# A weight stream in rows of 4,096 bytes in place of 8,192, on eight cores

## The chip, the cores and the metric

The kernel runs on 8 cores of one Trainium2 chip, each with its own program and its own copy of the weights. The cores don't talk to each other. The time is the device time in microseconds (us) of the slowest core, taken as the median over several runs; below 0.2% (about 2.3 us here) a difference can't be told from none.

## The reference

One layer of a diffusion backbone on 512 tokens of width 2048, with a 256-token context that only feeds the states of the recurrent branch:

```python
mod = silu_c @ w_ada[l] + b_ada[l]                      # 2048 x 12288
u = _modulate(_rms_norm(x, norm1_g[l]), sh1, sc1)
xa, ya, xb, xc, gl = jnp.split(u @ w_in[l], [...], axis=-1)
lru_out = ((h_f + h_b) * jax.nn.gelu(ya)) @ w_lru_out
merged = g_lru * lru_out + g_pool * pool_out + g_four * four_out
x = x + g1 * (merged @ w_out)
gate, up = jnp.split(u2 @ w_ffn_in, 2, axis=-1)
x = x + g2 * ((jax.nn.silu(gate) * up) @ w_ffn_out)
return _rms_norm(x, norm_f_g)
```

Everything is float32. What matters here is that every weight is read once and used for few rows: a core owns 64 of the 512 tokens.

## The kernel before, in words

Every core reads all weights from HBM, some 355 MB, in one fixed order (`ORDER`, made by `stream_order`, line 94), and computes with each piece as it comes. A piece is called an entry. There are 316 large entries of 128 partitions x 2048 floats (`ENTRY`, one megabyte; a partition's row is 8,192 bytes) and 52 small ones of 128 x 512 floats (`SMALL`, a quarter of a megabyte; rows of 2,048 bytes). On the host each entry is laid out as one contiguous block, `stream[n]` or `small[n]`.

Three kinds of entries are used by different engines:

- `panel` entries go to TensorE (line 611): four slices of 512 columns are multiplied with the core's 64 tokens. After the last entry of a panel, ScalarE copies the bank out (line 779) and TensorE turns it (line 649).
- `ada_v` entries go to VectorE (line 973), one instruction over all 2048 columns each.
- `wide` entries (small) go through ScalarE (line 766), VectorE (line 965) and TensorE (lines 635 to 638), for all 768 tokens.

In time: first the modulation panels (`ADA`), then a mixture of all three kinds (the string `MIX`), in which the recurrent branch's chain of VectorE, ScalarE and TensorE work runs, then only panels (`TAIL`, `OUT`, `FFN`, `DOWN`).

SBUF holds 7 slots of one entry each (`RING`), the last of which is cut in four for small entries while these last; once the activations of the wide part are dead, 9 late slots are added, so that there are 16. `slots` (line 153) gives each entry its slot, the how-many-eth user of this slot it is (`count`), and the entries that must have been used before.

The sync engine's queue (SP) issues all these transfers in the order of `ORDER` (lines 541 to 564): for each entry it waits until the slot's last users are done, and then issues one transfer, which adds 16 to the slot's semaphore when it has landed. The user waits in `has_landed` (line 519) for 16 times `count`. The inputs `prm`, `c_row`, `x_all`, `x_own`, `const` are issued on the same queue, among the first entries; the gate weights (8 x 256 KB) come by ScalarE's own queue.

`plan` (line 259) orders the engines' tasks at build time from estimated costs; it takes an entry's time to land from its width and knows nothing of the number of transfers, so the order of work is the same in both kernels.

Of the kernel before, what the change touches and what calls it, by code (L numbers as in the profile page):

```python
# [48 lines left out]
RING = 7  # L49
ENTRY = 2048  # L50
SMALL = 512
HI_RING = 4

LATE_INPUT, LATE_LRU, LATE_VECTOR = 6, 2, 1
# [60 lines left out]
def width(entry):  # L115

    if entry[0] == "wide" or (entry[0] == "panel" and PANELS[entry[1]][0] == "pool"):
        return SMALL
    return ENTRY
# [33 lines left out]
def slots():  # L153

    short = [n for n, e in enumerate(ORDER) if width(e) == SMALL]

    left = ([("wide", GROUPS + HEADS - 1, 3)] * LATE_INPUT + [("panel", PANEL_AT["out", 0], 0)] * LATE_LRU
            + [("ada_v", G2, KT - 1)] * LATE_VECTOR)  # L160
    last = [-1] * (RING * ENTRY // SMALL)
    for e in left:
        last += [ORDER.index(e)] * (ENTRY // SMALL)
    count, placed = {}, {}
    for n, e in enumerate(ORDER):
        w = width(e)
        if w == SMALL:
            choice = [((RING - 1) * ENTRY + i * SMALL, w) for i in range(ENTRY // SMALL)]
        elif n <= short[-1]:
# [85 lines left out]
def plan():  # L255
# [26 lines left out]
    for s, entry in enumerate(ORDER):  # L282
# [6 lines left out]
        for eng in ("act", "dve", "pe"):  # L289
# [12 lines left out]
            if kind == "wide":  # L302
                if eng == "act":
                    free = unit_used[u - HI_RING] if u >= HI_RING else 0
                    clock["act"] = max(clock["act"], landed, free) + T_HIGH
# [74 lines left out]
def build(nc, stream, small, gate_weights, x_all_in, x_own_in, prm_in, c_row_in, const_in, out):  # L380
    with ExitStack() as stack:
# [8 lines left out]
        def place(name, base, shape, dt=F32, off=0):  # L390
            return nc.alloc_sbuf_tensor_at(name, [P, *shape], dt, offset=base + off)

        def new(name, shape, dt=F32):
            return place(name, region(4 * int(np.prod(shape))), shape, dt)
# [4 lines left out]
        w_lo = place("w_lo", raw_at, [RING * ENTRY], F32R)  # L399
        w_hi = new("w_hi", [HI_RING, SMALL], F32R)  # L400

# [89 lines left out]
        def sem(name):  # L491
            return stack.enter_context(nc.semaphore(name))

        landed = {slot: sem(f"landed_{slot[0]}_{slot[1]}") for slot in sorted({slot for slot, _, _ in SLOT.values()})}
# [23 lines left out]

        def has_landed(eng, entry):
            slot, count, _ = SLOT[entry]  # L520
            eng.wait_ge(landed[slot], 16 * count)

        def raw(entry, first, n):

            here = SLOT[entry][0][0]
            if here < RING * ENTRY:
                return w_raw[:, here + first:here + first + n]
            return late[here // ENTRY - RING][:, first:first + n]

        def lows(entry, first, n):  # L530

            here = SLOT[entry][0][0]
            return w_lo[:, here + first:here + first + n]
# [3 lines left out]
        @block.sync  # L537
        def _(sp):
            sp.dma_start(prm[:, :], prm_in).then_inc(prm_landed, 16)
            sp.dma_start(c_row[0:1, :], c_row_in).then_inc(c_row_landed, 16)  # L540
            nbig = nsmall = 0
            for n, entry in enumerate(ORDER):
                if n in X_STEPS:
                    q = X_STEPS[n]
                    sp.dma_start(x_all[:, 4 * q:4 * q + 4, :], x_all_in[:, 4 * q:4 * q + 4, :]).then_inc(x_landed[q], 16)
                if n == 2:
                    sp.dma_start(x_own[:, :, :], x_own_in).then_inc(own_landed, 16)
                    sp.dma_start(const[:, :], const_in[:, 0:C_COUNT]).then_inc(const_landed, 16)
                    sp.dma_start(counts_flat[:, :], const_in[:, C_COUNT:NCONST]).then_inc(const_landed, 16)
                slot, _, before = SLOT[entry]  # L550
                for last in before:

                    if last[0] == "panel":
                        sp.wait_ge(panel_used, PANEL_BEFORE[last] + 1)
                    elif last[0] == "ada_v":
                        sp.wait_ge(ada_v_done, VEC_BEFORE[last] + 1)
                    else:
                        sp.wait_ge(wide_used, WIDE_BEFORE[last] + 1)
                if width(entry) == SMALL:
                    sp.dma_start(raw(entry, 0, SMALL), small[nsmall]).then_inc(landed[slot], 16)  # L560
                    nsmall += 1
                else:
                    sp.dma_start(raw(entry, 0, ENTRY), stream[nbig]).then_inc(landed[slot], 16)
                    nbig += 1
            for n, half in enumerate((slice(0, KT // 2), slice(KT // 2, KT))):

                sp.wait_ge(result_ready, n + 1)
                sp.dma_start(out[:, half, :], result[:, half, :]).then_inc(out_stored, 16)
            sp.wait_ge(out_stored, 32)

        @block.tensor
        def _(pe):
# [19 lines left out]
            def panel(entry):  # L592

                _, p, c = entry
                what, j, n = PANELS[p]
                last_k = {"pool": 0, "four": GROUPS - 1, "lru": HEADS - 1, "down": HT - 1}.get(what, KT - 1)
                if c == 0 and p >= 2:

                    pe.wait_ge(evacuated, p - 1)
                has_landed(pe, entry)  # L600
                for i in range(width(entry) // PW):
                    k = c * KC + i
                    rows, ready = stationary(p, k)
                    if i == 0:

                        pe.wait_ge(*ready)
                    if what == "pool":
                        ins = pe.matmul(bank[:, p % 2, :], rows, raw(entry, 0, PW), start=True, stop=True)
                    else:
                        half = slice(k % 2 * OWN, k % 2 * OWN + OWN)  # L610
                        ins = pe.matmul(bank[half, p % 2, :], rows, raw(entry, i * PW, PW), start=k < 2, stop=k >= last_k - 1)  # L611
                ins.then_inc(panel_used, 1)

            def wide(entry):
# [12 lines left out]
                for i in range(4):  # L627
                    k = 4 * q + i

                    pe.wait_ge(u_lo_done, k + 1)  # L630
                    high = w_hi[:, u % HI_RING, i * P:i * P + P]
                    low = lows(entry, i * P, P)
# [123 lines left out]
        def _(act):  # L756
            link = Chain(act, act_chain).link

            def high(entry):

                u = WIDE_BEFORE[entry]
                has_landed(act, entry)
                if u >= HI_RING:

                    act.wait_ge(wide_used, u - HI_RING + 1)
                act.activation(w_hi[:, u % HI_RING, :], raw(entry, 0, SMALL), ACT.Copy).then_inc(hi_done, 1)  # L766

# [190 lines left out]
        def _(dve):  # L958
# [8 lines left out]
            def ada_v(entry):  # L967

                _, a, t = entry
                has_landed(dve, entry)  # L970
                dve.wait_ge(c_row_ready, 1)
                src = raw(entry, 0, D)
                dve.scalar_tensor_tensor(src, src, 1.0, c_row[:, :], ALU.mult, ALU.mult, accum_out=mod2[:, a - G1, t:t + 1]).then_inc(ada_v_done, 1)  # L973
# [335 lines left out]
```

## Time and profile before

| | |
|---|---|
| median of 3 runs | 1135.43 us (1134.59 to 1136.75) |
| the profiled execution's own time | 1136.52 us |
| its span, from the first to the last instruction of the slowest core | 1134.7 us |
| bytes read from HBM by a core | 354.63 MB |
| mean rate over the span | 314 GB/s |

The profile is that of the slowest core. Its first part gives the busy time of each engine, its second the span in 40 slices (busy tenths, granted TensorE clock, share of the 16 DMA engines, GB/s), its third the DMA queues (q1 is SP's) with their packets and the time these took as a share of 16 engines. A packet is one row of one partition, or the four bytes by which a DMA engine reports to a semaphore. The fourth part follows the chain of work that ended last, the sixth lists transfers with the median time from issue to landing.

### The profile page before, as it was taken

How to read it: one execution, taken by the hardware profiler on the slowest of the kernel's cores; microseconds unless marked ns; L12 is line 12 of the kernel's file. 1: busy time of each engine (PE TensorE's matmuls, PEld its weight loads, DVE VectorE, ACT ScalarE, POOL GpSimd, SP SyncE). 2: the span in 40 equal slices, each digit the busy share in tenths (PEclk: the TensorE clock that was granted, in tenths of full speed). 3: DMA queues.
4: the chain of work that ended last, by engine and by line, in shares of the span. 5: the costliest groups of instructions: out<-in, count | busy, mean ns of one | idle time of the engine just before them, and what ended most of it. 6: DMA issues, size and time to landing. Idle time of an engine off the chain costs nothing.

```text
span 1134.7 us, 9878 instructions; the slowest of 8 cores (1116.2 to 1134.7 us)
## 1 busy us (share of the span) xinstructions
PE 890.3 (78%) x3896; PEld 440.2 (39%) x3896; DVE 390.8 (34%) x544; ACT 285.8 (25%) x439; POOL 0.2 (0%) x4
## 2 busy tenths in 40 slices
PE   4898779898888977568897308989999777666676
PEld 1343236666665646245542103433334222212222
DVE  1032387636787857367861240120000000000001
ACT  3230163111436540735740351011000000000000
POOL 0000000000000000000000000000000000000000
PEclk9899869898899997878899659778889999999999
DMA  9999999999989897739979948999999999999996
GB/s 295 330 317 314 342 323 335 314 338 328 334 279 340 281 301 274 264 137 320 357 259 336 346 202 292 334 337 327 331 347 342 328 343 346 332 343 341 337 347 250
DMA packets 55631, 355.81 MB, mean 314 GB/s; under 512 B 6177, under 2 KB 6433, under 8 KB 14625
## 3 DMA queue, kind: packets, MB, share of 16 engines
q1 hardware_dynamic: 54434, 353.08, 91.8%
q10 hardware_dynamic: 1152, 2.10, 0.6%
q8 instruction: 32, 0.52, 0.2%
q14 instruction: 13, 0.11, 0.0%
HBM read 354.63 MB, written 0.52 MB: 313 GB/s over the span
## 4 chain that ended last, share of the span: by engine, by line
PE 43%; DMA 40%; DVE 9%; issue 4%; ACT 2%; SPq 1%; DVEq 0%; ACTq 0%
PE bank L611 23%; DMA w_raw<-in_stream 23%; DMA late_raw<-in_stream 14%; PE bank L635 4%; PE bank L649 4%; PE bank L636 4%; PE bank L638 4%; DMA w_raw<-in_small 3%; DVE w_raw L973 2%; PE bank L684 2%; PE bank L685 1%; DVE lb L1084 1%; DVE lb L1077 1%; PE bank L716 1%; DVE lb L1075 1%
## 5 line engine op out<-in xcount | busy, mean ns | idle before, releaser
L779 ACT ACTIVATE turned<-bank 128x512 f32<-128x512 f32 x65 | 38.7, 596 | 540.9 <-PE bank L611 460.4
L973 DVE SCALAR_TENSOR_TENSOR w_raw<-w_raw,c_row 128x2048 f32<-128x2048 f32 x64 | 145.7, 2288 | 78.6 <-DMA w_raw<-in_stream 78.4
L635 PE MATMUL bank<-u_hi,w_hi 128*128 128x512 f32 x320 | 122.6, 383 | 62.1 <-issue 24.8
L611 PE MATMUL bank<-w_raw,own_u 128*64 128x512 f32 x424 | 106.4, 635 | 13.3 <-DMA w_raw<-in_stream 9.1
L611 PE MATMUL bank<-late_raw,v_f 128*64 128x512 f32 x384 | 99.0, 654 | 20.7 <-DMA late_raw<-in_stream 10.5
L636 PE MATMUL bank<-u_lo,w_hi 128*128 128x512 f32 x320 | 112.2, 367 | 0.0
L635 PEld LDWEIGHTS bank<-u_hi,w_hi 128*128 128x128 f32 x320 | 64.8, 203 | 98.0 <-issue 66.6
L638 PE MATMUL bank<-u_hi,w_lo 128*128 128x512 f32 x320 | 95.9, 366 | 0.0
L611 PE MATMUL bank<-w_raw,v_f 128*64 128x512 f32 x320 | 84.1, 663 | 11.2 <-DMA w_raw<-in_stream 8.2
L649 PEld LDWEIGHTS bank<-const,turned 128*128 128x128 f32 x520 | 67.9, 203 | 55.0 <-issue 54.4
L611 PE MATMUL bank<-w_raw,c_cols 128*64 128x512 f32 x256 | 69.3, 681 | 23.4 <-DMA w_raw<-in_stream 20.8
L1020 DVE TENSOR_TENSOR hid<-silu_f,bank 128x256 f32<-128x256 f32 x11 | 4.6, 421 | 230.3 <-PE bank L649 230.3
L649 PE MATMUL bank<-const,turned 128*128 128x64 f32 x520 | 75.4, 291 | 5.4 <-DVE t_gate L1005 3.2
L611 PE MATMUL bank<-late_raw,hid 128*64 128x512 f32 x208 | 51.9, 621 | 22.9 <-DMA late_raw<-in_stream 20.3
L766 ACT ACTIVATE w_hi<-w_raw 128x512 fp32r<-128x512 f32 x48 | 30.0, 627 | 152.4 <-DMA w_raw<-in_small 152.4
L636 PEld LDWEIGHTS bank<-u_lo,w_hi 128*128 128x128 f32 x320 | 64.9, 203 | 8.8
L611 PEld LDWEIGHTS bank<-late_raw,v_f 128*64 128x64 f32 x384 | 28.3, 147 | 83.6 <-issue 57.5
L638 PEld LDWEIGHTS bank<-u_hi,w_lo 128*128 128x128 f32 x320 | 55.3, 203 | 3.1
L611 PEld LDWEIGHTS bank<-w_raw,own_u 128*64 128x64 f32 x424 | 28.5, 143 | 68.1 <-issue 53.5
L611 PE MATMUL bank<-w_raw,hid 128*64 128x512 f32 x144 | 34.9, 605 | 15.6 <-DMA w_raw<-in_stream 14.0
L982 DVE SCALAR_TENSOR_TENSOR x<-bank,mod,x 128x64 f32<-128x64 f32 x16 | 3.4, 277 | 125.3 <-PE bank L649 125.3
L611 PEld LDWEIGHTS bank<-w_raw,v_f 128*64 128x64 f32 x320 | 23.2, 148 | 57.8 <-issue 39.9
(154 smaller groups left out, 811.6 us busy)
## 6 DMA issues: line engine op xcount, KB each, us to landing
w_raw<-in_stream SPq DMA_DIRECT2D x221, 1024.0 KB, 16.0
late_raw<-in_stream SPq DMA_DIRECT2D x95, 1024.0 KB, 31.9
w_raw<-in_small SPq DMA_DIRECT2D x52, 256.0 KB, 12.8
x_all<-in_x_all SPq DMA_DIRECT2D x4, 1536.0 KB, 23.2
gate_w<-in_gate_weights ACTq DMA_DIRECT2D x8, 256.0 KB, 8.2
x_own<-in_x_own SPq DMA_DIRECT2D x1, 512.0 KB, 20.6
out<-result SPq DMA_DIRECT2D x2, 256.0 KB, 2.1
const<-in_const SPq DMA_DIRECT2D x1, 420.0 KB, 20.5
```

The source lines that it names most:

```text
L611: ins = pe.matmul(bank[half, p % 2, :], rows, raw(entry, i * PW, PW), start=k < 2, stop=k >= last_k - 1)
L635: pe.matmul(bank[:, b, 0:z - a], high, u_hi[:, k, a:z], start=k == 0, stop=False)
L636: pe.matmul(bank[:, b, 0:z - a], high, u_lo[:, k, a:z], start=False, stop=False)
L638: ins = pe.matmul(bank[:, b, 0:z - a], low, u_hi[:, k, a:z], start=False, stop=k == KT - 1)
L649: ins = pe.matmul(cols[:, t, :], turned[:, p % 2, t * P:t * P + P], pair, start=True, stop=True)
L684: pe.matmul(bank[:, 6 + g, :], weights, xcv(h)[:, 0:T], start=True, stop=True)
L685: ins = pe.matmul(bank[:, 3, g * TC:g * TC + TC], weights, xcv(h)[:, T:TALL], start=True, stop=True)
L716: pe.matmul(bank[:, 4, :], ones[:, :], squares[:, k % SQUARES, 0:T], start=k == 0, stop=k == KT - 1)
L766: act.activation(w_hi[:, u % HI_RING, :], raw(entry, 0, SMALL), ACT.Copy).then_inc(hi_done, 1)
L779: act.activation(turned[:, p % 2, :], bank[:, p % 2, :], ACT.Copy).then_inc(evacuated, 1)
L973: dve.scalar_tensor_tensor(src, src, 1.0, c_row[:, :], ALU.mult, ALU.mult, accum_out=mod2[:, a - G1, t:t + 1]).then_inc(ada_v_done, 1)
L1075: dve.scalar_tensor_tensor(lb[:, d, :], lb[:, d, :], 1.0, xcv(h)[:, :], ALU.add, ALU.mult)
```

## The change

SP brings a large entry by two transfers, each of all 128 partitions but only 1024 of the 2048 columns, one after the other on the same queue and into the same slot. Both add 16 to the slot's semaphore, so a user waits for 32 per large entry. A small entry is as before (512 // 1024 is 0, and `or 1` makes it one).

```diff
@@ -49,6 +49,7 @@
 RING = 7
 ENTRY = 2048
 SMALL = 512
+PIECE = 1024
 HI_RING = 4
@@ -518,7 +519,7 @@
         def has_landed(eng, entry):
             slot, count, _ = SLOT[entry]
-            eng.wait_ge(landed[slot], 16 * count)
+            eng.wait_ge(landed[slot], 16 * count * (width(entry) // PIECE or 1))
@@ -560,7 +561,8 @@
                     nsmall += 1
                 else:
-                    sp.dma_start(raw(entry, 0, ENTRY), stream[nbig]).then_inc(landed[slot], 16)
+                    for first in range(0, ENTRY, PIECE):
+                        sp.dma_start(raw(entry, first, PIECE), stream[nbig, :, first:first + PIECE]).then_inc(landed[slot], 16)
                     nbig += 1
```

The data in HBM stay where they are: a transfer's rows are now 4,096 bytes long and start 8,192 bytes apart.

## Rows read from the trace of the kernel before

**Rows 1.** Spans and granted clocks of the slowest core and of the two dies.

```profile
core 6: 1134.7 us, clock 0.895
...
die 0 (median of its cores): 1126.4 us, clock 0.905
die 1 (median of its cores): 1123.6 us, clock 0.912
```

**Rows 2.** The page: chain that ended last, by engine.

```profile
PE 43%; DMA 40%; DVE 9%; issue 4%; ACT 2%; SPq 1%; DVEq 0%; ACTq 0%
```

**Rows 3.** Core 6 by stretches: busy PE, PEld, DVE, ACT, POOL; clock, DMA share, GB/s.

```profile
0.00:100.00 100.00, 81.43 (x302) 34.00 (x304) 20.02 (x40) 25.44 (x33) 0.20 (x4) 0.93 0.96 310
100.00:300.00 200.00, 165.94 (x722) 102.07 (x718) 115.56 (x148) 49.70 (x84) 0.00 (x0) 0.88 0.99 331
300.00:400.00 100.00, 92.09 (x466) 64.66 (x465) 82.54 (x104) 55.83 (x79) 0.00 (x0) 0.98 0.91 304
400.00:500.00 100.00, 62.42 (x288) 41.12 (x288) 58.96 (x71) 34.17 (x47) 0.00 (x0) 0.81 0.72 247
500.00:600.00 100.00, 89.92 (x412) 51.76 (x410) 64.86 (x82) 57.88 (x89) 0.00 (x0) 0.93 0.90 302
600.00:700.00 100.00, 47.67 (x196) 18.39 (x194) 25.04 (x30) 31.20 (x50) 0.00 (x0) 0.78 0.82 289
700.00:1100.00 400.00, 327.04 (x1412) 119.53 (x1408) 19.40 (x58) 28.33 (x52) 0.00 (x0) 0.91 1.00 338
```

**Rows 4.** DMA view, 920 to 1090 us, large entries alone: packets, MB, time's share.

```profile
q1 hardware_dynamic: 7924, 57.72, 99.6%
```

**Rows 5.** DMA view, 1102 to 1118 us: large entries alone, the neighbour done.

```profile
q1 hardware_dynamic: 907, 6.62, 100.6%
```

**Rows 6.** Core 7 by stretches, around the end of its weight stream.

```profile
1090.00:1100.00 10.00, 6.17 (x26) 1.65 (x28) 0.00 (x0) 0.00 (x0) 0.00 (x0) 1.00 1.00 353
1100.00:1110.00 10.00, 6.53 (x32) 2.22 (x28) 0.60 (x4) 0.60 (x1) 0.00 (x0) 1.00 0.35 125
```

**Rows 7.** DMA view, 1131 to 1135 us: the output's rows of 2,048 bytes alone.

```profile
q1 hardware_dynamic: 288, 0.52, 35.2%
```

**Rows 8.** DMA view, 100 to 300 us: large and small entries mixed.

```profile
DMA packets 11786, 66.25 MB, mean 331 GB/s; under 512 B 1306, under 2 KB 1306, under 8 KB 4506
...
q1 hardware_dynamic: 11776, 66.11, 98.8%
```

**Rows 9.** DMA view, 12 to 20 us: large entries and the 12,288-byte rows of x_all.

```profile
DMA packets 277, 2.57 MB, mean 321 GB/s; under 512 B 27, under 2 KB 27, under 8 KB 27
...
q1 hardware_dynamic: 277, 2.57, 99.3%
```

**Rows 10.** The queue SP, first 40 us: start, time, line, transfer, count.

```profile
0.73 0.39 SPq L539 DMA_DIRECT2D prm<-in_prm  x1
...
6.76 0.72 SPq L563 DMA_DIRECT2D w_raw<-in_stream  x1
7.53 4.39 SPq L545 DMA_DIRECT2D x_all<-in_x_all  x1
11.96 26.51 SPq L563 DMA_DIRECT2D w_raw<-in_stream  x7
```

**Rows 11.** The queue SP, 860 to 900 us.

```profile
859.76 16.76 SPq L563 DMA_DIRECT2D late_raw<-in_stream  x6
```

**Rows 12.** The queue SP where it isn't held back, at 502 us.

```profile
501.76 0.33 SPq L563 DMA_DIRECT2D w_raw<-in_stream  x1
```

**Rows 13.** DMA issues: count, KB each, median us from issue to landing.

```profile
w_raw<-in_stream SPq DMA_DIRECT2D x221, 1024.0 KB, 16.0
late_raw<-in_stream SPq DMA_DIRECT2D x95, 1024.0 KB, 31.9
```

**Rows 14.** The page: all DMA packets of the core, by size.

```profile
DMA packets 55631, 355.81 MB, mean 314 GB/s; under 512 B 6177, under 2 KB 6433, under 8 KB 14625
```

## Prediction, before the changed kernel was run

> **What bounds the kernel now.** I begin with the cores: core 6 ends last, at 1134.7 us, and no die stands out in clock [rows 1]. The profiled execution's own time is 1136.5, so 1.8 us lie around the span, and it stands 1.1 us above the median of 1135.4; the sum is made against 1136.5 and then lowered by 1.1. The chain that ended last is shared by TensorE (43%) and transfers (40%) [rows 2], so next I ask stage by stage which of them has no slack. The stretches [rows 3] show it: from 0 to 300 us and from 700 to 1100 us the 16 DMA engines are busy 96 to 100% of the time, at 310 to 338 GB/s, while between 300 and 700 their share is 0.72 to 0.91 and the chain of the recurrent branch sets the pace. So 700 us of the span move at the speed of the DMA engines, and in them a slower row is a longer kernel.
>
> What does a row cost there? Between 920 and 1090 us only large entries move [rows 4]. 57.72 MB are 7,046 rows of 8,192 bytes; they took 99.6% of 16 x 170 us, or 2,709 us: **384.5 ns a row**, its share of the semaphore's packets included. Between 1102 and 1118 us the same rows took 100.6% of 256 us for 808 rows: **318.7 ns** [rows 5]. What changed between the two is the neighbour: core 7's stream falls from 353 to 125 GB/s after 1100 us of its own span [rows 6] (that the two cores began together is my inference). So of a row's 384.5 ns some 66 are waiting for a memory that two cores share. The Trainium skill's "HBM Reference", section Specifications, has two cores share one HBM stack; the two rates agree with that.
>
> **The change, part by part.**
>
> *Removed and added.* 316 transfers of 8 rows per DMA engine become 632 of 8 rows, each row half as long: per engine 316 x 8 = 2,528 rows more and 316 semaphore packets more. Bytes, order, slots and instructions of the compute engines stay.
>
> *Price of one more row.* The trace has no stream of 4,096-byte rows, so I bound it. From unshared rows: the output's 0.52 MB, 256 rows of 2,048 bytes, took 35.2% of 64 us, 88 ns each with their semaphores [rows 7]; four are 352 ns against 318.7 for the same bytes in one row, so three more rows cost 33 ns, 11.1 each. (These are writes to HBM, the other direction.) From shared rows: between 100 and 300 us, q1 took 98.8% of 3,200 us for 66.11 MB, of which 4,506 - 1,306 = 3,200 rows have 2,048 bytes and the other 7,270 have 8,192 [rows 8]. With 384.5 ns for the latter, 366 us are left, 114.5 ns per small row, 458 per 8,192 bytes: three more rows cost 73.5 ns, **24.5 each**. That is the upper end. The lower end is zero, or below (second rival): while a row waits 66 ns for memory, 11 ns of an engine's own work may fit into the wait.
>
> *Where it counts.* Large entries that move in the full stretches: 129 from 700 to 1100 us (338 GB/s x 400 us), 57 from 100 to 300 (7,270 rows by 128), and some 22 in the first 100 (31.0 MB less 7.5 of other inputs): 208. The other 108 fall where the engines idle 9 to 28% of the time [rows 3], or after the neighbour has ended; there I cost them at nothing, and what covers them is the recurrent chain. If that cover failed, they would add half as much again. At 11.1 ns an entry takes 8 x 11.1 = 89 ns longer, and 208 make **18.5 us**; at 24.5 ns, 196 ns and **40.8 us**.
>
> *SP.* 316 more issues. Where nothing holds it back, one takes 0.33 us [rows 12], 0.35 to 0.72 among the first dozen [rows 10], so two fit easily in the 3.08 us (8 x 384.5 ns) in which an entry moves. But SP is held back: at 7.5 us, behind 12 transfers issued one by one since 0.73 us, the next took 4.39 us and the 7 after that 26.5 [rows 10]; from 860 us on 6 took 16.8 us, the pace of the data [rows 11]. By the landing times (31.9 us in the late part [rows 13], over 3.08) some ten to twelve transfers wait in line. If that limit counts transfers, the line now holds half the bytes, 5 to 6 entries, still 16 us of work. What is queued behind the held issue is the next entry's wait for its slot and then its transfer; since the line is full when SP is held, no DMA engine idles. Cost: zero.
>
> *The wait.* TensorE, ScalarE and VectorE wait for both halves, so nothing starts earlier; where the line is empty the second half is issued 0.4 us after the first, which moves for 1.5 us. Cost: zero, at most some tenths of a us at a few places.
>
> *Sum.* Between 0 and 18.5 us for rows at the unshared price, by how much of it fits into the waiting. The 2,048-byte rows speak for nothing fitting in, the 66 ns of waiting for all of it; I take half: 9.2 us. 1136.5 + 9.2 = 1145.7, less 1.1: **1145 us**, +0.8%. As a case of its own: 1138 to 1160.
>
> **The rivals.**
>
> *All of it fits into the waiting.* For: the pair of cores would take 2 x 414 GB/s and gets 2 x 340, so the memory and not the engine would set the pace, and an engine that asks a little later only waits a little less. Against: if that held strictly, the 2,048-byte rows between 100 and 300 us could not have lowered the rate from 338 to 331 with the engines 99% busy [rows 3]. Time: 1135, 1133 to 1138.
>
> *Shorter rows wait less (faster).* Between 12 and 20 us the line holds rows of 12,288 and 8,192 bytes [rows 9]: 277 packets less 27 of semaphores are 250 rows, 2.57 MB, so 127 of the first and 123 of the second, in 99.3% of 128 us. With 384.5 ns for the second, the first take 628 ns, 419 per 8,192 bytes: 34.5 more than 8,192-byte rows, although there are fewer rows to pay for. If long rows stand in each other's way in the memory, going from 8,192 to 4,096 may save as much again, or nothing. It decides once the waiting per 8,192 bytes falls by more than 11.1 of its 66 ns; at the full 34.5 the kernel gains 23.4 x 8 x 208 = 39 us (1096), at half of that net gain 19 us: **1116**. Against: the 12,288-byte rows also lie 49,152 bytes apart in HBM, so their distance and not their length may cost, and the new rows lie apart too.
>
> The Trainium skill's "DMA: Bandwidth & Descriptors", section iDMA fabric, has a measurement for this rival: load streams from SP, 1 MiB per transfer in 4 KiB rows, one on each core of a pair, got about 702 GB/s in total. That is 351 per core against the 340 of 8,192-byte rows here [rows 4]; an estimate from that page is 3% less time over the 208 entries, some 20 us. No run here shows it yet.
>
> *A price for each transfer (much slower).* If what slowed the rate between 100 and 300 us is a price of a small transfer and not of its rows, it is the same 196 ns on every added transfer: 1136.5 + 40.8 - 1.1 = **1176**. For: 26 small transfers in that stretch, the only thing that sets it apart in the DMA view. Against: other engines are busier in that stretch, too.
>
> The same page, section Rules for kernel authors, speaks against the change: at least 1 MiB per transfer, and its section on the anatomy of one transfer puts a fixed 2 us on each. By that, 316 more would add 632 us if nothing overlapped. The trace disagrees with so high a price: an entry moves in 3.08 us with ten waiting in line.
>
> *The rows are cut already.* If the DMA engines cut 8,192-byte rows themselves, little would change. Against: 55,631 - 14,625 = 41,006 packets have 8 KB or more, and 316 x 128 = 40,448 rows of large entries are among them [rows 14]. Time: 1135.
>
> **How the numbers follow.** Partly hidden, 1145: 0.39. All hidden, 1135: 0.19. Rows cut already: 0.02. Shorter rows wait less, 1116: 0.32. A price for each transfer, 1176: 0.08. So faster by over 0.2% (2.3 us, about what a measurement can tell) 0.32, within it 0.21, slower 0.47. The range reaches from 1110, which leaves out the stronger half of the faster case's prices but not its middle, to 1163, just past the unshared price with the cover lost for some entries; some 0.17 lies outside.
>
> **What would show it.** In the profile after: about 101,100 packets (40,448 rows and 316 x 16 semaphore packets more), and the large entries' rows counted under 8 KB. Between 920 and 1090 us, twice the time of a 4,096-byte row: 384 ns means all hidden, 390 my forecast, 395.6 nothing hidden, 409 a price per transfer, below 383 the faster case. After the neighbour's end, 318.7 should become some 330, whichever case holds. The share of the DMA engines stays near 1.00 from 700 to 1100 us; if it falls, SP or the line has run dry, and I was wrong about the queue. Between 300 and 700 us the end of each stretch should hardly move by itself; if the loss sits there, the cover was thinner than I took it.

## The result, and the profile after

The kernel with two transfers per entry takes **1193.91 us** (median of 4 runs, 1186.7 to 1200.9) against 1135.01 us (4 runs) of the kernel before beside it: ratio 1.0519, 95% interval 1.0440 to 1.0597, so 59 us slower, outside the range of 1110 to 1163. Its profiled execution took 1188.93 us. Disturbed runs are left out of all ratios, and where the text below quotes a kernel's microseconds beside a ratio, the ratio is the firmer of the two.

The page of the kernel after: packets and SP's queue, the chain by engine, and the transfers with their KB and median us to landing.

```profile
span 1187.1 us, 10194 instructions; the slowest of 8 cores (1161.0 to 1187.1 us)
...
DMA packets 101137, 355.85 MB, mean 300 GB/s; under 512 B 11233, under 2 KB 11489, under 8 KB 100577
...
q1 hardware_dynamic: 99938, 353.10, 90.6%
...
DMA 43%; PE 30%; DVE 11%; SPq 10%; issue 4%; ACT 3%; DVEq 0%; ACTq 0%
...
w_raw<-in_stream SPq DMA_DIRECT2D x442, 512.0 KB, 14.7
late_raw<-in_stream SPq DMA_DIRECT2D x190, 512.0 KB, 15.2
```

The 101,137 packets are the 101,100 foretold, and the large entries' rows are now all under 8 KB: the change does what it says. A transfer lands 15.2 us after its issue where one of twice the size took 31.9 [rows 13]; the bytes in line have halved. SP's own share of the chain has grown from 1% to 10% [rows 2].

Core 6 of the kernel after by stretches (columns as in [rows 3]):

```profile
0.00:100.00 100.00, 75.97 (x267) 32.49 (x267) 17.25 (x36) 24.64 (x32) 0.20 (x4) 0.88 0.92 286
100.00:300.00 200.00, 153.84 (x674) 90.97 (x672) 101.59 (x134) 46.75 (x75) 0.00 (x0) 0.89 0.96 306
...
600.00:700.00 100.00, 60.09 (x233) 23.36 (x231) 31.08 (x43) 33.79 (x47) 0.00 (x0) 0.84 0.94 318
700.00:800.00 100.00, 73.16 (x350) 32.71 (x352) 21.84 (x49) 20.02 (x41) 0.00 (x0) 0.85 0.81 264
800.00:900.00 100.00, 81.97 (x394) 30.16 (x391) 2.11 (x5) 8.41 (x15) 0.00 (x0) 1.00 1.01 332
900.00:1000.00 100.00, 68.91 (x318) 23.62 (x314) 1.68 (x4) 6.31 (x12) 0.00 (x0) 1.00 1.00 330
1000.00:1100.00 100.00, 66.34 (x298) 21.28 (x296) 2.13 (x7) 4.17 (x8) 0.00 (x0) 1.00 1.00 331
```

The late part behaves as a small price per row would have it: 331 GB/s in place of 338, the engines full. The first 300 us do not: 286 and 306 GB/s in place of 310 and 331 [rows 3], and the DMA share is lower, 0.92 and 0.96 in place of 0.96 and 0.99. By 300 us, 89.8 MB have come in place of 97.2 (GB/s times us), 7.4 MB less, which is 22 us of a stream of 338 GB/s. The stretch of share 0.81 from 700 to 800 is the end of the recurrent branch, which lay between 600 and 700 before: everything behind is moved.

Between 920 and 1090 us in the DMA view of the kernel after (packets, MB, share of 16 engines), where [rows 4] answers:

```profile
q1 hardware_dynamic: 15409, 56.12, 100.0%
...
late_raw<-in_stream SPq DMA_DIRECT2D x65, 512.0 KB, 17.9
```

2,720 us of engines over 6,851 times 8,192 bytes are **397.0 ns** per 8,192 bytes, against 384.5: what the prediction gave for "nothing hidden" (395.6), and no more. (All such numbers below are worked out in this way; between 920 and 1080 us they are 384.6 for the kernel before and 397.3 after.)

And from 1157 to 1163 us, when core 7's stream has ended (where [rows 5] answers):

```profile
q1 hardware_dynamic: 690, 2.50, 102.9%
```

98.8 us over 305 times 8,192 bytes are some 324 ns; about 330 were foretold, in place of 318.7. (The window of [rows 5] begins while core 7's last entries still land, at 1105.6 us of core 7's own span. From 1108 to 1118 us core 6 of the kernel before needs 311; the line stands under "I take half".)

Now the early part, 30 to 150 us, as 40 slices of 3 us in GB/s, and the queue's line. The kernel before:

```profile
GB/s 322 335 311 315 339 333 328 344 350 336 350 333 333 355 352 314 243 208 279 270 295 287 306 355 339 358 320 358 341 352 344 325 341 360 355 322 330 341 320 262
...
q1 hardware_dynamic: 5272, 38.82, 97.8%
```

The kernel after, same view and stretch:

```profile
GB/s 362 268 382 292 244 370 407 307 223 289 401 358 272 294 324 221 277 195 292 14 310 205 311 235 194 385 320 337 221 247 380 224 300 365 362 240 313 351 315 298
...
q1 hardware_dynamic: 9150, 35.05, 94.6%
```

Here is what the prediction has no term for. Before, the stream is smooth but for one dip; after, slices of 3 us swing from 194 to 407 GB/s, with a dip to 14, the engines idle 5.4% of the time instead of 2.2%, and 8,192 bytes cost 424.5 ns instead of 396.3. Core 6 is the dearest of the eight cores here in both profiles; the mean of the eight is 412 ns after and 390 before. The late part, with the same transfers, shows none of it.

SP's queue in the late part, from 860 us (start, us):

```profile
858.72 7.99 SPq L565 DMA_DIRECT2D w_raw<-in_stream  x5
866.75 18.73 SPq L565 DMA_DIRECT2D late_raw<-in_stream  x12
```

Twelve issues take 18.73 us, 1.56 each, half the 2.8 of [rows 11]: SP is held at the pace of the data, and the line holds some ten transfers before and after (31.9 us over 3.08 and 15.2 over 1.59), so half the bytes, as the prediction took it. That it doesn't simply count transfers is seen in e3 and e8.

### The profile page after: what moved, and what is told of

The parts are those of the page before. It is cut to its first block, busy times and chain, and to the rows that moved or that the text cites. A ratio compares the mean times of both kernels' runs of the same rounds, so it can differ in the third digit from the quotient of the medians.

```text
span 1187.1 us, 10194 instructions; the slowest of 8 cores (1161.0 to 1187.1 us)
## 1 busy us (share of the span) xinstructions
PE 876.1 (74%) x3896; PEld 434.7 (37%) x3896; DVE 390.9 (33%) x544; ACT 285.8 (24%) x439; POOL 0.2 (0%) x4
## 2 busy tenths in 40 slices
DMA packets 101137, 355.85 MB, mean 300 GB/s; under 512 B 11233, under 2 KB 11489, under 8 KB 100577
## 4 chain that ended last, share of the span: by engine, by line
DMA 43%; PE 30%; DVE 11%; SPq 10%; issue 4%; ACT 3%; DVEq 0%; ACTq 0%
DMA w_raw<-in_stream 21%; DMA late_raw<-in_stream 17%; PE bank L613 15%; SPq L565 9%; DMA w_raw<-in_small 4%; PE bank L637 3%; PE bank L638 3%; PE bank L651 3%; PE bank L640 3%; DVE w_raw L975 3%; PE bank L686 1%; DVE lb L1086 1%; SPq L546 1%; DVE const L1068 1%; PE bank L718 1%
## 5 line engine op out<-in xcount | busy, mean ns | idle before, releaser
L613 PE MATMUL bank<-late_raw,v_f 128*64 128x512 f32 x384 | 93.4, 611 | 42.4 <-DMA late_raw<-in_stream 25.6
L613 PE MATMUL bank<-w_raw,own_u 128*64 128x512 f32 x424 | 104.3, 623 | 16.9 <-DMA w_raw<-in_stream 7.4
L613 PE MATMUL bank<-w_raw,v_f 128*64 128x512 f32 x320 | 77.5, 610 | 21.8 <-DMA w_raw<-in_stream 17.4
L613 PE MATMUL bank<-late_raw,hid 128*64 128x512 f32 x208 | 52.5, 629 | 23.0 <-DMA late_raw<-in_stream 18.9
L613 PEld LDWEIGHTS bank<-late_raw,v_f 128*64 128x64 f32 x384 | 25.6, 138 | 103.8 <-DMA late_raw<-in_stream 43.4
L967 DVE TENSOR_TENSOR w_lo<-w_raw,w_hi 128x512 fp32r<-128x512 f32 x48 | 32.7, 686 | 41.5 <-ACT w_hi L768 41.5
## 6 DMA issues: line engine op xcount, KB each, us to landing
late_raw<-in_stream SPq DMA_DIRECT2D x190, 512.0 KB, 15.2
w_raw<-in_small SPq DMA_DIRECT2D x52, 256.0 KB, 14.4
```

What stands on the lines that cost most here:

```text
L967: dve.tensor_tensor(lows(entry, 0, SMALL), raw(entry, 0, SMALL), w_hi[:, u % HI_RING, :].bitcast(F32), ALU.subtract).then_inc(lo_done, 1)
```

## The experiments

Three theories stood at the start. The first: the rows' length is the price, wherever they lie. The second: their place in HBM is, since a transfer's rows now start 8,192 bytes apart and take only half of each such block. The third: the number of transfers is (issue, semaphores, a line with half the bytes). An expectation states what each gives for its run. Ratios are to the kernel before, run beside it, with 95% intervals. Where a change lays the weights out differently in HBM, the host's copy and the transfer change together. No kernel leaves out any computation.

### Rows, place or transfers

**e1** keeps two transfers of 4,096-byte rows, but each half of an entry is one contiguous block; the diff is against the kernel after.

```diff
-  sp.dma_start(raw(entry, first, PIECE), stream[nbig, :, first:first + PIECE])
+  sp.dma_start(raw(entry, half * PIECE, PIECE), stream[nbig, half])
+  stream = stream.reshape(len(big), P, 2, PIECE).transpose(0, 2, 1, 3)
```

> As the changed kernel, two transfers of 4,096-byte rows for each large entry, but the two halves of an entry lie in HBM one after the other, so that the rows of a transfer follow each other without gaps (4,096 bytes apart and not 8,192). Three theories for the 59 us: A, each added row and its semaphores cost a DMA engine some 11 ns, wherever it lies; B, rows 8,192 bytes apart wait longer for the memory; C, SP's line holds some eleven transfers whatever their size, so half the bytes are in line and SP is held back. A and C: no change, 1190 to 1200. B: the excess of the first 300 us (rows of 400 to 430 ns per 8,192 bytes in place of 385) goes, and only the price of A is left: 1150 to 1160.

Measured: **1.0197** (1.0173 to 1.0222). In the DMA view of this kernel, 30 to 150 us:

```profile
GB/s 269 337 292 345 360 337 333 345 355 322 343 332 318 325 306 355 313 112 281 279 273 325 348 289 350 328 378 315 356 317 358 358 345 332 328 310 268 295 313 348
...
q1 hardware_dynamic: 10128, 38.31, 96.5%
```

396.2 ns per 8,192 bytes (the mean of the eight cores is 397, against 412 after the change and 390 before), and the swings are gone but for one dip. Between 920 and 1080 us it needs 396.3, nearly what the kernel after needs:

```profile
q1 hardware_dynamic: 14622, 53.24, 100.6%
```

With the same number, length and order of transfers, three fifths of the loss vanish with the place of the rows, and the even late stretch has no part in it.

**e3** has the layout of e1, but one transfer per entry, of 256 rows of 4,096 bytes (against the kernel before):

```diff
-  sp.dma_start(raw(entry, 0, ENTRY), stream[nbig])
+  sp.dma_start(raw(entry, 0, ENTRY).rearrange("p (h n) -> p h n", n=PIECE), stream[nbig].rearrange("h p n -> p h n"))
```

> One transfer for each large entry as before, but 16 rows of 4,096 bytes per engine in place of 8 of 8,192: the two halves of an entry lie 524,288 bytes apart in HBM. Rows as in the change, transfers as before. A: 316 x 8 rows at 10 ns in the full stretches, 1150 to 1158. B: rows of one half follow each other without gaps, but two far places are read in turn; if distance as such costs, 1180 or more, if it is the skipped 4,096 bytes, 1150 to 1158. C: if the line counts transfers, 1150 to 1158 by A alone; if it counts rows, again half the bytes in line and 1180 to 1195.

Measured: **1.0149** (1.0127 to 1.0171). This is the price of shorter rows alone: 1.49% of 1131.6 is 16.9 us, or 6.7 ns for each of the 2,528 rows that a DMA engine has more. Its DMA view from 920 to 1080 us:

```profile
q1 hardware_dynamic: 13784, 53.15, 99.2%
```

391.4 ns against 384.6: 6.8 ns for the row more, the same number by another way. Its late transfers land sooner than those of the kernel before, although they are as large:

```profile
late_raw<-in_stream SPq DMA_DIRECT2D x95, 1024.0 KB, 22.7
```

At 3.13 us an entry some 7 transfers wait in line, where it was ten [rows 13]. With twice the rows in each, the line holds fewer, so it counts neither transfers nor bytes alone.

**e2** keeps the rows of 8,192 bytes and makes two transfers of 64 partitions each:

```diff
-  sp.dma_start(raw(entry, 0, ENTRY), stream[nbig]).then_inc(landed[slot], 16)
+  for first in range(0, P, P // 2):
+      sp.dma_start(raw(entry, 0, ENTRY)[first:first + P // 2], stream[nbig, first:first + P // 2]).then_inc(landed[slot], 16)
```

> Two transfers for each large entry as in the change, but cut by partitions: 64 partitions each, rows of 8,192 bytes as in the kernel before. The number of rows is that of before, the number of transfers and semaphore packets that of the change. A: only the 316 semaphore packets more per engine at 9 ns, 1138. B: no distance between rows, 1138. C: if the line counts transfers, the same loss as in the change less the rows' price, 1165 to 1180; if it counts rows, 1138.

Measured: 1454 to 1568 us in five runs; the lowest is 1.28 times the 1131.6 of the kernel before, far outside every theory. The page's packet line:

```profile
DMA packets 60689, 355.85 MB, mean 245 GB/s; under 512 B 11233, under 2 KB 11489, under 8 KB 19681
```

The rows are whole (apart from the semaphores' packets, as many under 8 KB as in [rows 14]), yet the rate falls to 245 GB/s. So this cut has a cost of its own and says nothing of the third theory; e8 takes its place. The Trainium skill's page "SBUF — State Buffer", section "Can I just issue two DMAs to hit both halves?", says that transfers to partitions 0 and 64 serialize, and that the ports in use are picked by a single transfer's span of partitions; the trace of e2 agrees in kind (245 GB/s).

**e8** cuts by even and odd partitions instead, the HBM laid out so that each is contiguous:

```diff
+  for half in range(2):
+      sp.dma_start(raw(entry, 0, ENTRY)[half::2], stream[nbig, half]).then_inc(landed[slot], 16)
```

> Two transfers of 64 partitions with rows of 8,192 bytes, as in the run with 1546 us, but one takes the even partitions and the other the odd ones, each from rows that follow each other in HBM. If that run was slow because a transfer wrote to the lower or the upper half of the partitions alone, this one is fast: semaphores only, 1133 to 1140, and this then is the price of twice the transfers in line (theory C: 1160 or more). If 64 partitions as such are slow, 1400 or more again.

Measured: **1.0044** (1.0020 to 1.0068), 5.0 us: the price of 316 transfers more, with their issues and semaphore packets, 16 ns each. Its line is not the change's:

```profile
late_raw<-in_stream SPq DMA_DIRECT2D x190, 512.0 KB, 26.9
```

At 1.55 us a transfer some 17 wait in line, with four rows per engine in each, and they hold more bytes than the change's line. The line of half the bytes is in e1, which costs 0.48% more than e3, so its price and that of the transfers together are no more than this.

**e6** moves whole rows of 8,192 bytes that lie 16,384 bytes apart, two entries being woven into each other:

```diff
+  sp.dma_start(raw(entry, 0, ENTRY), stream[nbig // 2, :, nbig % 2, :])
```

> The kernel before in transfers and rows (one transfer, 8,192 bytes a row), but two entries that follow each other are woven in HBM, so that a transfer's rows lie 16,384 bytes apart. The run with the halves together put 35 us on the distance of rows. If distance as such costs (every second piece skipped), 1150 to 1170, with rows above 400 ns in the first 150 us and none of the price of short rows. If only the half-and-half use of an 8,192-byte block costs, 1132 to 1136.

Measured: 1.0013 (0.9991 to 1.0035). Lying apart costs nothing by itself.

**e7** is the change, with 4,096 unread bytes behind every row of an entry, so that a transfer's rows start 12,288 bytes apart:

```diff
+  stream = np.concatenate([stream, np.zeros((len(big), P, PIECE), np.float32)], axis=2)
```

> The changed kernel with a gap of 4,096 unused bytes behind each row of HBM, so that the rows of a transfer lie 12,288 bytes apart: still apart, but no longer all in the same half of an 8,192-byte block. If it is the always-equal half that makes rows wait, the loss falls to that of the halves together, 2.0%: about 1154. If distance as such costs, it stays at 5%: 1185 to 1200.

Measured: **1.0179** (1.0152 to 1.0207), 20.3 us against the change's 58.9. Early (30 to 150 us) its line reads

```profile
q1 hardware_dynamic: 10434, 39.22, 98.0%
```

which is 393.0 ns against the change's 424.5 (mean of the eight cores: 395 against 412). The rows are as far apart as the change's or farther; what is different is that they no longer take the same half of each 8,192-byte block. The Trainium skill's "DMA: Bandwidth & Descriptors", section Latency and other measured facts, tells of rows at a pitch of a large power of two (512 KiB to 8 MiB), where the rate at 4 MiB came back when the pitch was padded by 4 KiB, and it calls channels of the HBM that all streams meet at once an inference. e7 agrees in kind, at a pitch of 8,192 bytes.

**e12** tests that reading without a second transfer: e3, with every row in the lower half of an 8,192-byte block, whose upper half is never read.

```diff
+  sp.dma_start(raw(entry, 0, ENTRY).rearrange("p (h n) -> p h n", n=PIECE), stream[nbig, :, :, 0:PIECE].rearrange("h p n -> p h n"))
+  stream = np.concatenate([stream, np.zeros_like(stream)], axis=3)
```

> As the run with one transfer of short rows (1.5% over before), but every 4,096-byte row lies in the lower half of an 8,192-byte block of HBM; the upper halves hold zeros and are never read. In the change the DMA engines read lower and upper halves by turns, and once they are out of step with each other, both kinds are read at a time. Theory: what costs is that all engines read the same half at once, and being out of step relieves it. Then nothing relieves it here, and the loss is there in the late part, too: rows of 8,192 bytes above 430 ns throughout, 1220 us or more. Rival, that gaps between a transfer's rows cost something fixed: as the change's 5%, 1185 to 1195. Rival, that only the row price counts: 1149.

Measured: **1.0473** (1.0424 to 1.0521), 3.2% above e3, where the change is 3.2% above e1. The total is what a fixed price of gaps would give, but gaps as such are free in e6, and in e7 with rows as short as these and gaps twice as long. So the half is the cause, not the number of transfers. But rows this way were expected to be slow all along, and they are not. From 920 to 1080 us:

```profile
q1 hardware_dynamic: 13861, 53.44, 99.0%
```

388.5 ns on this core, 393 in the mean of the eight, where e3 has 391.4 in both. This loss, too, is made early: at 30 to 150 us its engines idle 6.2% of the time and 8,192 bytes cost 404.4 ns (mean of the eight 410, against 393 in e3).

### When the loss is made

**e4** makes the change for the panels from `gate_lru` on (`pieces` is 2 where `SPLIT` holds and 1 elsewhere, and the waits count accordingly); **e5**, with `n < FIRST_TAIL`, for all that is ahead of them.

```diff
-  for first in range(0, ENTRY, PIECE):
+  step = ENTRY // pieces(n, entry)
+  for first in range(0, ENTRY, step):
+  SPLIT = lambda n: n >= FIRST_TAIL
```

> The change for the panels from gate_lru on alone (the last 144 large entries); all entries ahead of them come in one transfer. In the changed kernel's profile the last stage, from about 726 us to the end, takes 461 us against 444 before. A: 144 x 8 rows at 11 ns, 1146 to 1150. B and C: as the profile has it, 17 us more, 1150 to 1154. If the early part's loss is only a late part's wait that shows early, the time is well above 1160.

> The counterpart of the run with the late panels alone: the change for all large entries ahead of gate_lru, one transfer for the later ones. The late part alone cost 1.5%. If the loss is the sum of its parts, 5.2 less 1.5, 3.7%: about 1173. If the early loss is partly won back in a late stage that has more room, less, 1150 to 1165. By the price of rows alone (172 entries, at most 1.4%), 1147.

The counts of entries in these two expectations are swapped: 144 large entries lie early, 172 late. Measured: e4 **1.0152** (1.0128 to 1.0176), e5 **1.0270** (1.0205 to 1.0335). The smaller part of the entries makes nearly two thirds of what the two lose; together they make 4.2 of the 5.2%, within the intervals. e5 stays below the 3.7% of a plain sum, and wins back 3 us between entries 195 and 250 (table).

The landing of the entries shows where, in us later than in the profile of the kernel before (mean of the 8 cores; entries counted from 0; chips differ by a few us, as e6 shows, which is as fast as the kernel before):

| entry | 31 | 90 | 195 | 250 | 367 (last) |
|---|---|---|---|---|---|
| after | 10.8 | 20.3 | 31.2 | 40.5 | 48.3 |
| e12 | 14.4 | 24.5 | 33.7 | 43.3 | 47.6 |
| e1 | 2.2 | 6.3 | 11.2 | 13.1 | 19.8 |
| e3 | 0.7 | 3.9 | 4.0 | 6.5 | 12.0 |
| e6 | -0.3 | 0.4 | -2.4 | -3.4 | -4.8 |
| e4 | -0.3 | -0.1 | -2.0 | 10.2 | 14.4 |
| e5 | 8.8 | 16.7 | 27.1 | 24.0 | 24.7 |

In the kernel before, the five entries land at 132, 270, 564, 753 and 1114 us. The change loses on e1 8.6 us by entry 31, 14 by entry 90, 20 by entry 195, 27 by entry 250, and hardly more: 28.5 at the end. e4 loses its 12 us between entries 195 and 250, where the recurrent branch ends, and 4 in the 117 entries behind. So half of these 28.5 us are lost in the first 270 us, a fifth in the next 294 us, a quarter behind the change of stage, and next to nothing where the stream runs evenly.

There the 16 DMA engines are also served unevenly: from the first engine's landing to the last one's a transfer takes, between 100 and 150 us, 3.6 us after the change against 1.9 in e1 (2.1 before, in transfers of twice the size), and 6.5 in e12. But late it takes 5.8 us after and 10 in e12, at full speed. Being out of step costs nothing late, so I asked whether something hinders the engines early from getting out of step.

**e10** and **e11** run the change and the kernel before with the 7 early slots all along: if the 16 late slots give the engines room, the late part of e10 should become as slow as the early one.

```diff
-LATE_INPUT, LATE_LRU, LATE_VECTOR = 6, 2, 1
+LATE_INPUT, LATE_LRU, LATE_VECTOR = 0, 0, 0
```

> The changed kernel without the nine late slots, so that the late part has seven as the early part. To be read against the kernel before without late slots, in the same call. In the change the engines' landings of one transfer lie 5.8 us apart in the late part, and rows cost what short rows cost anywhere (394 ns); in the early part, with fewer bytes allowed in line, they lie 4 us apart and rows cost 410 to 430. Theory: the slots limit how far engines get out of step, so with seven slots the late rows rise above 400 ns too and the loss against its own control is 6% or more. Rival: the early part is slower for what other engines do there; then the late rows stay at 394 and the loss stays near 5%.

> The kernel before without the nine late slots: the control of the run above. Late rows 384 ns as before; the time grows by what the smaller ring costs at the step from the recurrent branch to the panels alone, some 5 to 20 us, since fewer entries can be fetched ahead there: 1140 to 1155.

Measured: 1.0607 (1.0563 to 1.0652) and 1.0173 (1.0139 to 1.0207); their quotient is 1.043, not more than the change's 1.052, and the late rows of e10 cost 395.6 ns. Slots are not it.

**e13** and **e14** empty the line four times in the late part, in the change and in the kernel before: if it is the start that costs, with all engines in step, every pause should cost the change more.

```diff
+PAUSES = (270, 295, 320, 345)
+                if n in PAUSES:
+                    sp.wait_ge(panel_used, PANEL_BEFORE[ORDER[n - 1]] + 1)
```

> The changed kernel with four pauses in the late part: ahead of the entries 270, 295, 320 and 345 SP waits until TensorE has used the entry before, so that the line runs dry and all DMA engines begin anew together. To be read against the kernel before with the same pauses, in the same call. Theory of the equal half, as the runs left it: it costs while the engines are in step, after each beginning, and stops once the landings of a transfer lie some 6 us apart. Then each pause costs the change some 4 to 8 us more than the kernel before, and the ratio to the control rises from 1.05 to 1.065 or 1.08. Rival: the early part is slow for another cause of that part; then the pauses cost both the same (some 5 us each) and the ratio stays at 1.05.

> The kernel before with the same four pauses, as the control: each pause costs the time from the last row's landing to the next one's, some 4 to 7 us, so 1148 to 1162.

Measured: 1.0611 (1.0538 to 1.0684) and 1.0130 (1.0071 to 1.0189), quotient 1.047: no more than without pauses. Behind a pause the change's 8,192 bytes cost 477 ns in the first 4 us (401 in e14), 404 from 4 to 10 us (386), 363 from 10 to 20 us (371, so less than e14), and 397 from 20 to 40 us (389), which is a price of the rows' kind again. The effect of a start is there, but it is gone in 10 us, and this theory falls by its size.

**e16** lays the large entries in HBM in the opposite order, so that the early ones come from the late ones' place:

```diff
-  stream[nbig, :, first:first + PIECE]
+  stream[len(stream_big) - 1 - nbig, :, first:first + PIECE]
```

> The changed kernel with the large entries laid out in HBM in the opposite order: the first entry read is the last one in memory. In the change the rows of the first 150 us cost 410 to 450 ns per 8,192 bytes and those of the late part 394. If the place in HBM decides, the slow rows move to the late part (above 405 after 800 us) and the first 150 us fall below 400. If the time in the run decides (engines or cores of a pair in step), nothing changes: early 410 to 450, late 394, and the total stays 4.5 to 5.5% over before.

Measured: 1.0435 (1.0390 to 1.0481). At 30 to 150 us:

```profile
GB/s 370 326 246 249 325 321 247 348 408 356 235 340 389 317 352 351 128 285 37 127 348 318 296 395 292 199 330 363 281 369 367 265 281 365 374 340 247 345 366 313
...
q1 hardware_dynamic: 9641, 36.57, 94.8%
```

The swings are there again, 407.7 ns; from 920 to 1080 us it needs 388.6. Both, and the total, lie a little below what was expected, but the slow rows have not moved. It is the time in the run that decides, not the place in HBM.

**e17** leaves the first 32 entries whole (`SPLIT = lambda n: n >= 32` in the diff of e4).

> The change for all large entries but the first 32 of the order (the modulation panels), which come in one transfer each. In the changed kernel the entry 31 lands 10.8 us later than before, the entry 195 31 us, the last 48. If the loss of the first panels is made only there, at the start of the stream, 11 us are saved: 4.2% over before. If being slow is a matter of the time since rows of one half began, the first panels read after entry 32 are slow in their place, and 4.6 to 5.2% stay.

Measured: 1.0423 (1.0373 to 1.0474). Entry 31 lands as before (-0.3 us), and from there the loss grows much as it did, to 18.9 us at entry 195 and 33.0 at the last. What the first panels lose is lost there alone and not handed on to the rest, and being slow is no matter of the time since rows of one half began.

### The other way: longer rows

**e9** joins the last 146 large entries into 73 transfers with rows of 16,384 bytes (two slots side by side); **e15** does it for 132, from the first panel of `FFN` on.

```diff
+  elif n >= FIRST_PAIR:
+      if (n - FIRST_PAIR) % 2 == 0:
+          sp.dma_start(raw_pair(entry), pairs[(n - FIRST_PAIR) // 2]).then_inc(landed[slot], 16)
```

> The other direction, as a version that may beat both: the last 146 large entries come in 73 transfers of two entries, rows of 16,384 bytes into two slots side by side. If a row's price is what the runs showed (one and a half per cent for 2,528 rows more per engine, 7 ns each), 584 rows fewer per engine save 4 us and the fewer semaphores one more: 1126 to 1129 against 1132. If longer rows wait longer, as the 12,288-byte rows of x_all seemed to, 1132 to 1150; two of the sixteen slots are not used by pairs and a pair is waited for as a whole, which may cost up to 3 us at the end.

> The run with pairs moved from 340 to 343 GB/s in the late part, but SP waited up to 56 us for two free slots at the step out of the recurrent branch. Here the pairs begin later, with the first panel of the feed-forward part (132 entries in 66 transfers). If that wait was what it lost, the gain of the rate is left: 132 entries at 25 ns, 3 us, so 1129 to 1131 against 1133. If waiting for a pair as a whole is what costs, 1134 to 1140.

Measured: 1.0066 (1.0045 to 1.0086) and 1.0056 (1.0020 to 1.0091). The rows do gain: 380.8 ns per 8,192 bytes in e9 against 384.6. But a pair needs two free slots at once, and SP waits for them at the beginning. e9's waits of SP (us in total, times, longest):

```profile
SPq L584 <- PE bank L644: 434.4, 71, 56.5
```

One wait of 56.5 us there leaves the stream 9.7 us late at entry 236, more than the rows give back. (The kernel before waits 40.5 us at that place.) Beginning later does not take the loss away: in e15 SP waits 13.5 us for the first pair, and the stream, 4.1 us ahead at entry 230, is 6.8 us late at entry 240. None of these versions beats the kernel before.

## Why the prediction was wrong

The sum of the parts, by the runs: shorter rows 16.9 us (e3), the second transfer 5.4 (e1 less e3, 5.0 by e8), rows in one half of each block 36.6 (the change less e1; 36.8 by e12 less e3). Together 58.9; the three are successive differences and must add up to it, so what bears them out is that e8 and e12 give the last two by another way. The change's own interval leaves some 9 us either way on the largest.

**"Price of one more row": the step that failed.** Its bounds came from the rows' number and length, and the lower end and the upper end both took it that 4,096 bytes cost the same wherever they lie. The change also makes all rows of a transfer take the same half of each 8,192-byte block, and this has the largest term of all, 36.6 us, which stands in no case. I had mentioned that the new rows lie apart, as a point against the faster rival, and put no price on it; distance as such, which I meant, is free (e6).

**"I take half": near in size, the count of places failed.** A row more costs 6.7 ns in e3, where half of 11.1 was taken. The term was 9.2 us for 208 of 316 entries, and measured 16.9, which is 6.7 ns for every one of the 2,528 rows. Whether the rest of a row's price is hidden in the waiting is not decided. Where the neighbour has ended, core 6 of the kernel before (1108 to 1118 us) and core 1 of e3 (1116 to 1126 us) have

```profile
DMA packets 586, 4.28 MB, mean 428 GB/s; under 512 B 64, under 2 KB 64, under 8 KB 64
q1 hardware_dynamic: 586, 4.28, 101.5%
...
DMA packets 1072, 4.14 MB, mean 414 GB/s; under 512 B 62, under 2 KB 62, under 8 KB 1072
q1 hardware_dynamic: 1072, 4.14, 102.5%
```

By the packets' time that is 311 ns per 8,192 bytes against 324.5, 13.6 for a row more, twice the 6.8 beside a busy neighbour: as if half of it went into the wait. By the bytes moved it is 10 ns alone (428 and 414 GB/s) and 8 beside the neighbour (340 and 333 GB/s between 920 and 1080 us), so little of it would. Either way the price is not higher where the memory is shared. The 11.1 itself rested on 318.7, from a window in which core 7 was not yet silent, and on rows written to HBM; with 311 the same sum gives 13.7, what e3's rows cost alone by the packets' time.

**"There I cost them at nothing": wrong.** Between 300 and 700 us the idle engines and the recurrent chain were to cover the rows. The loss is carried through and grows there: 20.3 us at entry 90 (270 us), 31.2 at entry 195 (564 us). The shorter rows alone have some part in it: against e6, e3 is 3.5 us late at entry 90 and 6.4 at entry 195.

**SP and the line: nearly right.** The line holds half the bytes (15.2 us to landing), as it was taken to, but not because it counts transfers: some 7 of e3's wait in it and some 17 of e8's. The cost is not zero, but small: at most the 5.4 us by which e1 is above e3, which also hold the semaphore packets. That the chain now gives SP 10% is no measure of it: SP is held by a line that is full.

**The rivals.** Rows cut already: wrong, the packets say so. All hidden: wrong, 397 ns in the late part. A price for each transfer: it has one, 16 to 17 ns of the kernel's time and not 196 on each of 16 engines in the full stretches; 1176 came nearer to the result than the forecast, and by a wrong mechanism. Shorter rows wait less: wrong; where the rows are free of the half (e3), they cost more in the late part (391.4 against 384.6 ns) and do not gain in the early one (390.4 between 30 and 150 us, against 389.1 for the long rows of e6). The estimate from the Trainium skill's "DMA: Bandwidth & Descriptors", section iDMA fabric, 351 GB/s for a core with 4 KiB rows, is not met by any run here with such rows beside a busy neighbour (331 GB/s after, 335 at most, in e4); the measurement decides. The 2 us per transfer that the prediction sets against the change is given by the Trainium skill's "DMA: Bandwidth & Descriptors" for transfers that GpSimd issues, and these are SP's; e8 has 16 ns.

**What stays open.** Rows in one half cost 3.2% here, and a pad of 4,096 bytes takes that away: this is shown. Why they cost it mostly early and behind the change of stage, and nothing in the even stream, is not. The place in HBM (e16), the slots (e10), and a start in step (e13) are excluded as causes of that size, and most of the loss is made where the split entries are (e4, e5, e17). That the two cores which share a memory ask for the same places of their own copies at the same time, since all cores run the same program, and drift apart only later, is not tested; cores with different orders of entries were not run. One trace speaks against it, if the two cores of a pair begin together: in e16 an entry never lands more than 8 us apart on cores 2 and 3, and 2 us apart at both entry 31 and entry 350, yet their rows of 920 to 1080 us cost only 391 and 389 ns.

## What to carry to other kernels

Before a transfer is cut, look at the addresses that each piece reads, not only at its row length: cut so that a piece is contiguous in HBM, or pad its rows, and let it span all partitions evenly. Price one row more on a full DMA engine at several ns, even where the engine spends part of its time waiting for a shared memory, and count the rows of every stage, also of those that seem covered. A steady late stretch is no witness for the beginning: the same transfers paid there only the price of their rows.

## What the runs showed of the hardware that was not expected

- Two transfers to partitions 0 to 63 and 64 to 127 made the kernel at least 1.28 times as long (e2), the same cut by even and odd partitions 1.0044.
- Rows of 4,096 bytes that all lie in the same half of 8,192-byte blocks: 424.5 ns per 8,192 bytes between 30 and 150 us with two transfers (mean of the eight cores 412), 393.0 with 4,096 bytes of padding (mean 395), and hardly a difference late (397.3 and 395.1).
- 16 engines that end a transfer 10 us apart (e12, late part) still move 334 GB/s: being out of step is no loss by itself.
- SP's line holds some ten transfers of eight rows per DMA engine, of 4,096 or 8,192 bytes (after, before), some 7 of sixteen rows (e3) and some 17 of four (e8), worked out from the late transfers' time to landing and the time in which one moves.
- A row twice as long gains little: 380.8 ns per 8,192 bytes for rows of 16,384, against 384.6.
